# Softmax scaling moved from ScalarE to VectorE, and the gate products of a step split around the weighting

## The edit

ScalarE's scaling of the probabilities (a copy with a scale per row) is removed. VectorE does it right after the inverse of the row sum, with a `tensor_scalar` in place, and signals the probabilities itself. On TensorE the gate products of a step, which came in one run between the weighting and the turn, are halved: one half comes before the weighting, one after it.

```diff
             for p in range(PAIRS + WEIGH_LAG):
                 if p < PAIRS:
                     scores(p)
+                k = FILLS[FLUSH + p]
+                fill(k - k // 2)
                 if p - WEIGH_LAG >= IDX_PAIRS:
                     weigh(p - WEIGH_LAG)
-                fill(FILLS[FLUSH + p])
+                fill(k // 2)
                 if IDX_PAIRS <= p - TURN_LAG < PAIRS:
                     turn(p - TURN_LAG)
@@ ScalarE
-                for n in (2 * p, 2 * p + 1):
-                    if N_IDX <= n < len(ITEMS):
-                        ext, c = ITEMS[n][3], n % 4
-
-                        act.wait_ge(sem("sum_inverse"), n - N_IDX + 1)
-                        act.activation(soft[c][:, 0:ext], soft[c][:, 0:ext], ACT.Copy, scale=stat[:, 2, c:c + 1]
-                                       ).then_inc(sem("probs"), 1)
@@ VectorE
             def normalise(n):
                 ext, s, c = ITEMS[n][3], n - N_IDX, n % 4
                 dve.wait_ge(sem("exped"), s + 1)
-                if s >= 4:
-
-                    dve.wait_ge(sem("probs"), s - 3)
-                dve.reciprocal(stat[:, 2, c:c + 1], stat[:, 1, c:c + 1]).then_inc(sem("sum_inverse"), 1)
+                own(dve.reciprocal(stat[:, 2, c:c + 1], stat[:, 1, c:c + 1]))
+                dve.tensor_scalar(soft[n % 4][:, 0:ext], soft[n % 4][:, 0:ext], stat[:, 2, c:c + 1], None,
+                                  ALU.mult).then_inc(sem("probs"), 1)
```

## The program it belongs to

```python
o_a = fox_attention(fq, fk, fv, logf)            # 8 heads of 64, causal, with forget gates
o_b = dsa_attention(dq, dk, dv, iq, ik, iw, k_sel)   # 8 heads, top 128 keys by an indexer
o_c = memory_attention(mq, km, vm)               # 4 heads of 128 over 256 memory tokens
# each: p = softmax(q k^T * scale + ...); out = p v
proj = jnp.einsum('bsnw,nwd->bsnd', branches, w_branch[l])
gates = jax.nn.sigmoid(g.reshape(B, S, N_BRANCHES, D))
h = h + jnp.sum(gates * proj, axis=2) @ w_out[l]
```

## The kernel as it stood

| | |
|---|---|
| time, median of 3 runs | 1852.62 us (1852.08 to 1852.79) |
| profiled execution | 1852.08 us, span 1850.3 us |
| PE busy | 1788.2 us (97%) |
| ACT busy | 672.5 us (36%) |
| DVE busy | 794.8 us (43%) |
| POOL busy | 806.5 us (44%) |

### Its profile

How to read it: one execution, slowest core, us unless ns; L and a number is a source line. 1 busy time by engine, 2 the same in 40 slices (tenths; PEclk the granted TensorE clock), 3 DMA queues, 4 the chain that set the end, 5 groups by cost and what they waited for, 6 DMA issues and landing times.

```text
span 1850.3 us, 23276 instructions
## 1 busy us (share of the span) xinstructions
PE 1788.2 (97%) x8458; PEld 1440.0 (78%) x8458; DVE 794.8 (43%) x1127; ACT 672.5 (36%) x1060; POOL 806.5 (44%) x355
## 2 busy tenths in 40 slices
PE   7999999999999999999999999999998999999997
PEld 5888888877777777777878888888765788888885
DVE  4333340077777876236443333301675533333003
ACT  4323231163222477785343232212413532323212
POOL 4444444454443522324454444444522544444443
PEclk9999999999999999999999999999999999999998
DMA  4222222322333221112322222222241222222221
GB/s 170 99 97 95 94 99 98 106 100 83 114 114 115 74 69 47 50 43 80 103 80 102 91 101 92 101 92 101 86 137 46 80 91 101 92 99 93 102 91 57
DMA packets 51070, 170.58 MB, mean 92 GB/s; under 512 B 6584, under 2 KB 7096, under 8 KB 50880
## 3 DMA queue, kind: packets, MB, share of 16 engines
q1 hardware_dynamic: 46368, 161.86, 25.2%
q10 hardware_dynamic: 4640, 7.89, 1.4%
HBM read 161.84 MB, written 2.11 MB: 89 GB/s over the span
## 4 chain that ended last, share of the span: by engine, by line
PE 64%; issue 15%; DVE 9%; POOL 8%; ACT 3%; DMA 1%; ACTq 0%; POOLq 0%; DVEq 0%; SPq 0%
PE bank L464 18%; PE bank L465 17%; PE bank L466 17%; POOL weights_low L401 7%; PE bank L646 5%; PE bank L717 1%; PE bank L691 1%; PE bank L808 1%; DVE head_root L1386 1%; DVE input_low L1247 1%; DVE top_keys L1492 1%; PE bank L708 1%; PE bank L589 1%; DVE tile L1377 1%; DVE tile L1378 1%
## 5 line engine op out<-in xcount | busy, mean ns | idle before, releaser
L401 POOL TENSOR_TENSOR weights_low<-raw_weights,weights_high 128x1024 fp32r<-128x1024 f32 x296 | 730.1, 2467 | 1023.4 <-ACT weights_high L906 1023.4
L906 ACT CAST weights_high<-raw_weights 128x1024 fp32r<-128x1024 f32 x296 | 311.2, 1051 | 956.4 <-PE bank L466 886.6
L464 PE MATMUL bank<-input_high,weights_high 128*128 128x512 f32 x1488 | 593.1, 399 | 26.9 <-DVE input_low L1247 20.5
L465 PE MATMUL bank<-input_high,weights_low 128*128 128x512 f32 x1488 | 583.5, 392 | 0.0
L466 PE MATMUL bank<-input_low,weights_high 128*128 128x512 f32 x1488 | 583.3, 392 | 0.0
L464 PEld LDWEIGHTS bank<-input_high,weights_high 128*128 128x128 f32 x1488 | 281.9, 189 | 101.8 <-issue 23.4
L465 PEld LDWEIGHTS bank<-input_high,weights_low 128*128 128x128 f32 x1488 | 282.3, 190 | 59.4 <-issue 2.6
L466 PEld LDWEIGHTS bank<-input_low,weights_high 128*128 128x128 f32 x1488 | 281.8, 189 | 60.0
L464 PE MATMUL bank<-hidden_high,weights_high 128*128 (+1 forms) x528 | 205.4, 389 | 0.0
L465 PE MATMUL bank<-hidden_high,weights_low 128*128 (+1 forms) x528 | 205.4, 389 | 0.0
L466 PE MATMUL bank<-hidden_low,weights_high 128*128 (+1 forms) x528 | 205.4, 389 | 0.0
(11 more groups left out here) (220 smaller groups left out, 1673.7 us busy)
## 6 DMA issues: line engine op xcount, KB each, us to landing
raw_weights<-weights SPq DMA_DIRECT2D x296, 512.0 KB, 3.4
tile<-tile ACTq DMA_DIRECT2D x36, 64.0 KB, 2.3
residual<-x_t SPq DMA_DIRECT2D x4, 512.0 KB, 7.9
out_t<-out_t SPq DMA_DIRECT2D x8, 256.0 KB, 2.2
glu_stacked<-glu_padded SPq DMA_DIRECT2D x24, 64.0 KB, 3.4
glu_stacked<-glu_padded ACTq DMA_DIRECT2D x24, 64.0 KB, 3.5
mem_in<-mem_t ACTq DMA_DIRECT2D x1, 1024.0 KB, 7.2
tile<-forget_sums ACTq DMA_DIRECT2D x4, 256.0 KB, 3.9
```

The lines of the kernel that those rows point to most:

```text
L401: pool.tensor_tensor(wl[:, u % SPL, :], raw[:, u % RAW, :], wh[:, u % SPL, :].bitcast(F32), ALU.subtract).then_inc(low_done, 1)
L464: pe.matmul(out, wh[:, u % SPL, w], rh, start=start, stop=False)
L465: pe.matmul(out, wl[:, u % SPL, w], rh, start=False, stop=False)
L906: act.copy(wh[:, u % SPL, :], raw[:, u % RAW, :]).then_inc(high_done, 1)
```

## Timing with the edit

The kernel now needs 0.54% more time.

The kernel takes 1861.29 us (median of 5 runs, 1859.64 to 1863.54) against 1852.62 us before: 8.7 us more. Over all 19 runs of it on record, whose median is 1862.27 us, the ratio to the kernel before is 1.0054 (95% interval 1.0043 to 1.0065), so about 10 us slower. The profiled execution after took 1862.35 us, with a span of 1860.5 us.

The account below looks back on a forecast made before the run. The prediction took TensorE to set the attention stage's pace: about 5.4 us gained (4.5 of copy waits, 0.92 at the stage's end) against 6.4 us for second starts, sum +1.0, so 1853.5 us, range 1846.5 to 1860.0.

Parts of the forecast that it names:

- VectorE's added work is absorbed: Attention steps on VectorE: two scalings add 0.7 us or more a step, entered as no cost since next scores need earlier shifts.
- The sign of it: VectorE's tensor_scalar times quoted in the prediction: 0.36 us for 384 elements uncontended, 1.21 us for 512.
- The later weighting and the second start: TensorE, attention steps: 4.5 us of copy waits vanish; starting gate products twice costs 0.2 us net in 32 steps, 6.4 us.
- the middle 4.5 us: TensorE's idle weight loading for the turned copies, 7.5 us without the 3.0 us wait at the stage's end; should vanish.
- The feared opposite: TensorE: the additional gate-product start hides under running products, time falls by 5.4 us to 1847.2 us; faster overall had 0.27.
- The stage's end: End of the attention stage, where ScalarE works without pause: the last pair's two scalings leave its queue, gaining 0.92 us.

## Looking back

### Why the prediction was wrong

**The main cause.** Moving the scaling to VectorE made VectorE the slowest engine in the 16 fox steps (those of the first of the three attentions), where it also searches the top keys, because its scalings wait there for GpSimd. These steps went from 74.5 to 86.6 us, which is more than the whole loss. With the move alone the kernel took 1862.84 us; with ScalarE scaling the fox pairs and VectorE the rest, 1854.08 us; with a form of the scaling that does not wait for GpSimd on all pairs, 1854.47 us. With the split of the gate products alone it took 1854.32 us. Before the change it was 1852.62 us, and 1850.49 us beside these runs.

**The step that failed: "VectorE's added work is absorbed".** The prediction put two scalings at 0.7 us a step or more, saw that VectorE searches in the same steps, and took the addition as absorbed, because the next scores need only earlier shifts. So it entered the sum with nothing. Both halves fell.

- The size: a scaling in the fox steps took 0.78 us in the mean (24.9 us for 32), not 0.36. Undisturbed ones took 0.29, 0.35, 0.42 and 0.48 us by size, 12.3 us for the 32; the other 12.6 us are waits for GpSimd's 2.4 us subtraction and the 1.3 us multiplication behind it. The sign of it stood in the prediction: a tensor_scalar of 512 elements that had taken 1.21 us in the kernel before. It was quoted beside 0.36 us; what it had met, or how often that would happen, was not asked. It had met GpSimd's multiplication:

```profile
719.90 1.27 POOL L448 TENSOR_TENSOR gates<-gates,token_factor 128x512 f32<-128x512 f32 x1
720.24 1.21 DVE L1453 TENSOR_SCALAR top_keys<-top_keys 128x512 f32<-128x512 f32 x1
```

- The absorption: lag between engines delays a loss, it does not pay for it. VectorE was busy for 60.5 of the 74.5 us of the fox steps before, and for 83.2 of 86.6 after. Of the 22.7 us more, 10.6 came out of its 14.0 us of idle time and 12.1 made the steps longer; the 3.4 us that stayed idle were there as well with the form that does not wait. So the plain scalings alone would about have filled the idle time, as an estimate, and the waits are what went over. In a stretch in which VectorE sets the pace there was little later slack to vanish in: 2 of the 12.1 us came back by the second pair of the next attention.

The Trainium skill (SBUF — State Buffer, Who interferes with whom) states that `tensor_scalar` can run in a mode that takes the port pair shared with GpSimd, that whichever engine issues first holds the pair for its whole instruction and the other blocks, and that the form which also writes its accumulator does not take part. The traces agree as far as VectorE's waits go: a scaling of 256 elements issued 0.53 us into a 2.38 us subtraction took 2.00 us and ended 0.15 us after it, and with the accumulator none of 80 scalings took more than 749 ns. That GpSimd is blocked in its turn, no run here shows. How many scalings would meet GpSimd could have been estimated from the trace before: it was busy for 22.86 of the 74.53 us of the fox steps, so about 10 of 32, and 10 did.

**The later weighting and the second start: about right in size, not in place.** The prediction expected the middle 4.5 us of TensorE's waits for the turned copies to vanish, and 6.4 us to be paid for a second start of the gate products in 32 steps, 1.9 us net. With the split alone these waits fell by 3.8 us, to 0.7; the idle weight load ahead of the weighting, for which nothing visible is waited, rose from 2.2 us in 8 steps to 11.6 us in 32, now that the weighting follows gate products. At the start of the gate products, where the prediction had put the cost, the idle load rose only from 5.5 to 7.7 us. In that kernel's trace the fox steps were 0.5 us slower and the 22 steps behind the first dsa pair 1.6 us, 2.1 us net; its time was 3 to 4 us above the kernel before (ratio 1.0018, 1.0008 to 1.0027). That the net comes near the 1.9 us is in part luck. The feared opposite, a start hidden under running products and 1847.2 us, did not come.

**The stage's end: right.** The prediction expected 0.92 us from the last two scalings leaving ScalarE's queue; from the last pair's shift to the next weight cast it became 0.8 us shorter (6.27 to 5.48), and with the split alone it stayed at 6.28.

Not settled: whether the split's cost comes on top of the move's. Against the same 1850.49 us the split alone costs 3.8 us, the move alone 12.4 (4 runs) and both together 11.8 (the 19 runs' 1862.27). The 22 steps behind the first dsa pair do show the split in the full change (99.4 us, 99.6 with the split alone, 97.9 before and with the move alone). In the fox steps TensorE waits for VectorE anyway, which could hide it; no run isolates it.

### What to carry to other kernels

Before moving elementwise work to VectorE, count its idle time in the steps that get the work, not over the span, and list what GpSimd does in them: here every scaling from SBUF to SBUF that met a GpSimd operation waited for it. If a slow outlier of the same operation is in the trace already, find out what it met, and multiply by how often that will happen. On an engine with time to spare the same collisions cost nothing here (the later steps took 99.6 us with and without them), so move the work only for the steps where there is room, or use a form that does not collide.

### What the runs showed of the hardware

- The faster scaling was the worse one. 512 elements took 0.48 us undisturbed and up to 2.6 us beside GpSimd; with an unused accumulator they took 747 ns every time, plus 83 ns for the read, and the kernel was about 7 us faster.
- The search's maximum and replacement did not stretch, GpSimd or not: with 512 elements they kept means of 691 and 676 ns with the change, 693 and 676 ns before it. GpSimd's own subtraction kept its 2.39 us median too.
- A weight load that follows the 128-row gate products and belongs to 64-column weighting stands idle for about 0.36 us, with no wait in the trace to name for it; that is twice the 0.17 us at the start of the gate products. The Trainium skill (TensorEngine Tiling (Array Packing), Key Properties) says that a change of the tiling mode drains TensorE. The trace agrees in so far as the pause comes in the 32 steps with 64-wide heads, and not in the 8 mem steps with full tiles. But in the kernel before, the same weighting followed 128-row mask products of 128 columns in the fox steps, and its load shows no such pause there. The length of the last gate product, 512 columns and 0.40 us, may have its part; no run separates the two.
